# An encoder kernel: the first head's weights loaded a stage earlier, and another loop order in the output projection's first tile

**Trace summary.** How to read it: one execution, slowest core, us unless ns; L and a number is a source line. 1 busy time by engine, 2 the same in 40 slices (tenths; PEclk the granted TensorE clock), 3 DMA queues, 4 the chain that set the end, 5 groups by cost and what they waited for, 6 DMA issues and landing times. The chain is left out here.

```text
span 1732.8 us, 21770 instructions
## 1 busy us (share of the span) xinstructions
PE 1489.6 (86%) x7021; PEld 1137.6 (66%) x7021; DVE 1046.9 (60%) x1535; ACT 777.2 (45%) x1344; POOL 356.7 (21%) x415
## 2 busy tenths in 40 slices
PE   5997994899999769977999999957984699999980
PEld 4786564789999648844777777723662577777760
DVE  4551893467777743155776776639346677777754
ACT  4334862256565652034655655512113255555530
POOL 2000001211111000021333433411010243443330
PEclk9998996999999989998999999976997799999995
DMA  5000003101000032087899999939023599999957
GB/s 196 27 26 1 1 1 96 37 1 37 1 1 1 1 117 94 1 305 279 314 356 368 368 359 365 344 138 377 1 107 136 181 355 364 366 373 365 368 189 296
DMA packets 87686, 316.92 MB, mean 183 GB/s; under 512 B 23180, under 2 KB 41269, under 8 KB 60478
## 3 DMA queue, kind: packets, MB, share of 16 engines
q1 hardware_dynamic: 58527, 211.10, 33.6%
q10 hardware_dynamic: 9792, 71.31, 10.3%
q0 software_dynamic: 19296, 33.60, 5.2%
HBM read 298.12 MB, written 54.53 MB: 204 GB/s over the span
## 5 line engine op out<-in xcount | busy, mean ns | idle before, releaser
L88 DVE TENSOR_TENSOR w_lo_e<-w_raw,w_hi_e 128x2048 fp32r<-128x2048 f32 x128 | 289.9, 2304 | 61.8 <-ACT w_hi_e L1701 61.8
L1664 PE MATMUL ps<-w,hiddenT_e 128*128 128x512 f32 x512 | 234.2, 600 | 8.5 <-DVE hiddenT_e L1759 8.5
L1701 ACT ACTIVATE w_hi_e<-w_raw 128x2048 fp32r<-128x2048 f32 x122 | 228.0, 1928 | 0.0
L1684 PE MATMUL ps<-w_hi_e,xT_hi_e 128*128 128x512 f32 x512 | 206.8, 404 | 0.0
L1684 PE MATMUL ps<-w_hi_e,xT_lo_e 128*128 128x512 f32 x512 | 200.8, 392 | 0.0
L1684 PE MATMUL ps<-w_lo_e,xT_hi_e 128*128 128x512 f32 x512 | 200.1, 391 | 0.0
L1664 PEld LDWEIGHTS ps<-w,hiddenT_e 128*128 128x128 f32 x512 | 98.2, 192 | 108.1 <-issue 103.3
L1609 POOL DMA_INDIRECT y_rows<-y_block_e,scatter_rows x64 | 65.0, 1016 | 346.7 <-DVE y_block_e L1764 312.3
L1712 ACT ACTIVATE y_block_e<-ps 128x512 f32<-128x512 f32 x64 | 38.2, 597 | 213.0 <-PE ps L1664 213.0
L88 DVE TENSOR_TENSOR xT_lo_e<-ps,xT_hi_e 128x512 fp32r<-128x512 f32 x132 | 85.0, 686 | 58.4 <-ACT xT_hi_e L1707 58.4
L898 PE MATMUL ps<-w_qkv_hi,hT_mix_hi 128*128 128x384 f32 x256 | 91.4, 357 | 26.5 <-DVE w_qkv_lo L88 26.5
(11 more groups left out here) (328 smaller groups left out, 2936.6 us busy)
## 6 DMA issues: line engine op xcount, KB each, us to landing
w_raw<-in_expert_w SPq DMA_DIRECT2D x128, 1024.0 KB, 11.4
w<-in_expert_w ACTq DMA_DIRECT2D x60, 1024.0 KB, 10.1
h_rows<-h_ffn SPq DMA_DIRECT2D x16, 512.0 KB, 8.3
y_by_token_mix<-y_rows SPq DMA_DIRECT2D x8, 1024.0 KB, 12.6
w_fourier_dft<-fourier_rows SPq DMA_DIRECT2D x4, 2048.0 KB, 25.1
y_by_token<-y_rows ACTq DMA_DIRECT2D x8, 1024.0 KB, 9.9
w_qkv_raw<-in_w_in SPq DMA_DIRECT2D x12, 512.0 KB, 5.5
w_ssd_raw<-in_w_in SPq DMA_DIRECT2D x5, 1024.0 KB, 5.7
```

The source lines that it names most:

```text
L88: return e.tensor_tensor(out=out, in0=a, in1=b, op=op)
L1664: last = nc.tensor.matmul(g.ps[:, 5 + half, :], hT[:, j, :], w2s[:, s, j, half * HALF:(half + 1) * HALF], start=j == 0, stop=j == 1)
L1684: last = nc.tensor.matmul(g.ps[:, s, :], a[:, s, j, :], b[s][:, :, j, :], start=j == 0 and n == 0, stop=j == KT - 1 and n == 2)
L1701: nc.scalar.activation(wh[s][:, n, :, :], raw[:, s, n, :, :], ACT.Copy).then_inc(whr, 1)
```

**Starting point.**

| | us |
|---|---|
| median of 3 runs | 1733.91 (1732.31 to 1734.73) |
| profiled execution, its time | 1734.62 |
| its span in the trace | 1732.8 |
| TensorE busy in the span | 1489.6 (86%) |
| VectorE busy | 1046.9 (60%) |
| ScalarE busy | 777.2 (45%) |
| `attention`, first load issued to the last write of `mixed` | 277.2 to 630.8 |
| `project_out`, from its first load issued | 631.7 |

**Reference program.**

```python
def diff_ssd_mixer(h, w_in, ...):
    proj = h @ w_in
    q, k, v, z, xbc, dt_raw = jnp.split(proj, SPLIT_POINTS, axis=-1)
    q = rmsnorm(q.reshape(b, s, N_DIFF_HEADS, 2, DIFF_QK_DIM), q_norm)
    k = rmsnorm(k.reshape(b, s, N_DIFF_HEADS, 2, DIFF_QK_DIM), k_norm)
    v = v.reshape(b, s, N_DIFF_HEADS, DIFF_V_DIM)
    ...
    attn = diff_attention(q, k, v, lam, subln, lambda_init)
    ssd = ssd_mixer(z, xbc, dt_raw, ...)
    mixed = jnp.concatenate([attn.astype(h.dtype), ssd.astype(h.dtype)], axis=-1)
    return mixed @ w_out
```

**Modification.** The raw buffer of head 0's weights is allocated outside both stages, at the address that `attention` gave it, which in the scan is the part of `xbcT` that holds the first three channel tiles; the scan reads tiles 4 and 5. SyncE issues the three loads in the scan, on a semaphore of its own, and `attention` no longer issues them. The table `negdist` is loaded first in `attention`. In `project_out` token tile 0 runs both column halves of a weight chunk before the next chunk; the transposes of tile 1 come after chunk 3 instead of between the halves, those of tile 2 after the last chunk.

```diff
-def ssd_scan(nc, g, xbcT, xs, mixed, draw):
+def ssd_scan(nc, g, xbcT, xs, mixed, draw, first_qkv):
...
+        w_qkv = io["w_in"][0].rearrange("(p j) n -> p j n", j=KT)
         with nc.Block() as block:
+            @block.sync
+            def _(sp):
+                for n in range(3):
+                    sp.dma_start(first_qkv[:, n], w_qkv[:, :, n * HALF:n * HALF + P]).then_inc(g.first_qkv_loaded, 16)
+
...
-def attention(nc, g, hT, low, mixed):
+def attention(nc, g, hT, low, mixed, raw):
...
-        raw = sb("w_qkv_raw", [P, 3, KT, P])
+        sb("w_qkv_raw_space", [P, 3, KT, P])
...
-                for h in range(HEADS):
-                    if h:
-                        sp.wait_ge(wlr, 3 * h)
+                sp.dma_start(dist[:], io["c_negdist"]).then_inc(dl, 16)
+                for h in range(1, HEADS):
+                    sp.wait_ge(wlr, 3 * h)
                     for n in range(3):
                         sp.dma_start(raw[:, n], w_in[:, :, h * P + n * HALF:h * P + n * HALF + P]).then_inc(wl, 16)
-                    if h == 0:
-                        sp.dma_start(dist[:], io["c_negdist"]).then_inc(dl, 16)
...
-                    act.wait_ge(wl, 48 * (h + 1))
+                    if h == 0:
+                        act.wait_ge(g.first_qkv_loaded, 48)
+                    else:
+                        act.wait_ge(wl, 48 * h)
...
+                    def products(j, half):
+                        n = slice(half * HALF, (half + 1) * HALF)
+                        for m, (a, b) in enumerate(((srcT, w_hi), (srcT, w_lo), (low, w_hi))):
+                            last = nc.tensor.matmul(g.ps[:, 4 + 2 * (t % 2) + half, :], a[:, j, t * P:(t + 1) * P], b[:, j, n],
+                                                    start=j == 0 and m == 0, stop=j == KT - 1 and m == 2)
+                        return last
+
+                    if t == 0:
+                        for j in range(KT):
+                            pe.wait_ge(wlr, j + 1)
+                            for half in range(2):
+                                last = products(j, half)
+                            if j == 3:
+                                transposes(1)
+                        last.then_inc(pr, 1)
+                        transposes(2)
+                        continue
                     for half in range(2):
-                        n = slice(half * HALF, (half + 1) * HALF)
                         for j in range(KT):
-                            if t == 0 and half == 0:
-                                pe.wait_ge(wlr, j + 1)
...
+                            last = products(j, half)
...
+            first_qkv = nc.alloc_sbuf_tensor_at("w_qkv_raw", [P, 3, KT, P], F32, offset=-(-nc.sbuf_base // 32) * 32)
...
```

More of the change, by code:

```diff
@@ L565, in _ @@
                 conv(5)
-def ssd_scan(nc, g, xbcT, xs, mixed, draw):
+def ssd_scan(nc, g, xbcT, xs, mixed, draw, first_qkv):
+    io = g.io
     NC = T
@@ L999, in _ @@
                     if i == 3:
-                        act.wait_ge(wl, 96)
+                        act.wait_ge(wl, 48)
                         for n in range(3):
@@ L1187, in _ @@
                     wait(pe, xa, t - 1)
+                    def products(j, half):
[14 more added lines that the diff above has]
+                        continue
                     for half in range(2):
-                        n = slice(half * HALF, (half + 1) * HALF)
                         for j in range(KT):
-                            if t == 0 and half == 0:
-                                pe.wait_ge(wlr, j + 1)
-                            for m, (a, b) in enumerate(((srcT, w_hi), (srcT, w_lo), (low, w_hi))):
-                                last = nc.tensor.matmul(g.ps[:, 4 + 2 * (t % 2) + half, :], a[:, j, t * P:(t + 1) * P], b[:, j, n],
-                                                        start=j == 0 and m == 0, stop=j == KT - 1 and m == 2)
+                            last = products(j, half)
                         if t < 4:
@@ L2225, in build @@
         g.norm_inputs_loaded = [[g.sem(f"{n}_loaded_ffn{layer}") for n in ("gain", "router", "router_bias")] for layer in range(2)]
+        g.first_qkv_loaded = g.sem("first_w_qkv_loaded")
         g.h_stored = [g.sem(f"h_stored_{n}") for n in range(2)]
@@ L2240, in build @@
                 with stage(nc):
-                    ssd_scan(nc, g, xbcT, xs, mixed, draw)
+                    ssd_scan(nc, g, xbcT, xs, mixed, draw, first_qkv)
             with stage(nc):
-                attention(nc, g, hT, low, mixed)
+                attention(nc, g, hT, low, mixed, first_qkv)
             low_space.__exit__(None, None, None)
```

**Outcome.** New time over old: 0.9922, so faster.

The changed kernel takes 1720.88 us (median of 4 runs, 1720.32 to 1725.20), the kernel before 1734.06 us (4 runs, 1732.31 to 1734.73): 13.2 us less, a ratio of 0.9922 with a 95% interval of 0.9907 to 0.9936. The profiled execution took 1720.32 us, its span is 1718.5 us against 1732.8 us.

The account below looks back on a forecast made before the run. TensorE was taken to wait for weights in two places with nothing else left to run, so time removed there moves everything behind it: 1733.9 - 8.4 - 2.2 = 1723.3 us, range 1721.2 to 1725.8.

Parts of the forecast that it names:

- two terms: Opening of attention, -8.4 us, and output projection's first token tile, -2.2 us: TensorE's waits for weights removed.
- The loads: Opening of attention: head 0's weights already there, ScalarE starts where the load issue starts now; -8.4 us.
- The projection's first tile: Output projection, token tile 0: two halves per chunk fill the wait for the next weight chunk; -2.2 us.
- The fear of a lower clock: Output projection's 81.5 us: granted clock 1.00 to 0.83, 16.7 us more, kernel 1740 us; given little, slower 0.02.
- the two places: Head 0's weights at attention's opening and the output projection, where TensorE waits for weights; -8.4 and -2.2 us.

Follow-up runs that it names:

- a kernel with the same attention: Only the output projection's first tile changed against the kernel before, loads left in attention: 1732.11 us (12 runs), ratio 0.9980.
- second comparison: The changed kernel run again with nothing else altered, against 17 runs of the kernel before: 1723.26 us (6 runs), ratio 0.9927.

**Why the prediction was right in its two terms and wrong in its range.**

**The main cause.** The time fell because two waits for weights on TensorE's path are gone, 8.44 and 2.53 us of the 14.3 us between the two traces. The larger is at the opening of `attention`, where every engine waited for three loads issued only then. In the trace the first projection matmul follows the stage's opening by 5.79 us instead of 14.23 us, and with the early loads alone the kernel took 1727.3 us against 1735.4 us, 8.1 us less. The smaller is in the output projection's first token tile, where TensorE waited for each next chunk of weights; with its new order alone the kernel took 1732.1 us, 3.3 us less.

**The loads: right.** It was forecast that ScalarE would start at the opening, with the 5.75 us from there to the first matmul left as they are, in which the weights are split into high and low parts, for 8.4 us. Measured were 8.44 us. A little was taken back behind: from the second token tile on, score tiles of heads 0 and 1 stand 8.0 us nearer to the opening than in the trace before, as full clock came 4.95 us behind the first projection matmul and not 3.68 us.

**The projection's first tile: right, a little small.** It was forecast that two column halves per chunk fill the waits for the next chunk, for 2.2 us. From the tile's first matmul to the transposes of tile 2 it went from 16.26 to 13.73 us, 2.53 us; with the clock rising 3.9 us behind the first matmul in both orders it is 2.3 us.

**The fear of a lower clock: rightly held small.** It was feared that without the waits the granted clock of the output projection would fall from 1.00 to 0.83. It is 1.00 behind the first tile, as before.

**The step that failed: everything outside the two places was put at nothing, and the range left too little room for it.** The sum took 10.6 us off and its range went down to 12.7 us off; no reason for that width was given, and the three runs of the kernel before that were at hand lay within 2.4 us. Measured were 13.2 us less (four runs with four, ratio 0.9922, 0.9907 to 0.9936). In the two traces 10.97 us lie in the two places, which alone would have given 1723.1 us, inside the range; 3.33 us lie outside them. There TensorE's granted clock falls to its lower level, 1.2 GHz, for some 3 us behind short idle times in some executions and not in others. The profiled execution of the kernel before had two such dips, of 1.5 and 1.7 us, in stretches that the change does not touch; both ran without them in a kernel with the same attention. Seventeen more runs of the kernel before lay between 1730.8 and 1738.4 us, and the changed kernel's ten between 1718.6 and 1725.2 us.

A second comparison, six runs with seventeen, gave 12.1 us less (0.9927, 0.9910 to 0.9944), and the two parts alone add up to 11.4 us. Its 1723.3 us is the number forecast, by luck: the kernel before stood at 1735.4 us there and not at the 1733.9 us that the sum started from.

The Trainium skill, page "TensorE: Matmul & The Clock Gate", section "What's actually happening", says that one kernel can run different numbers of its first matmuls at the lower clock from run to run. The traces agree, though they are of different kernels with the same instructions in this tile: in the old order the first output tile reached full clock 3.87 and 4.78 us behind its first matmul, in the new one 3.51, 3.88, 3.91 and 5.25 us.

**What stays open.** Whether the whole gains some tenths to 1 us more than the 11.0 us of its two terms was not settled: the interval holds 11.0 us in the second comparison and just misses it in the first (11.1 to 16.1 us). Between the first projection matmul and the first output matmul, where the matmuls are the same, the three traces with all loads early took 345.5 to 345.9 us and the three with a load at the opening 347.1 to 347.7 us. The difference is one of clock dips, and no run here decides whether the early loads make them rarer or chance did. Behind the output projection's first tile no such order shows: 1076.6 and 1078.3 us in two traces of the changed kernel, 1078.0 us before.

**What to carry to other kernels.**

Where a stage opens with a load that only reads inputs, look for bytes of the stage before that are already dead, and issue the load there: here nearly the whole time from issue to first use came off, 8.44 of 8.48 us. Move every load of the group: with one of the three left behind, 4.8 of the 8.4 us were lost. Where the first tile eats weights chunk by chunk as they are prepared, run all the work that a chunk allows before the next. When a forecast is within 1% of a time of this kind, follow the same instructions through both traces, book as the change only what lies where the code differs, and look at the other stretches in several traces of each kernel before calling them chance.

**What the runs showed of the hardware.**

A TensorE idle time of 1.90 us was followed by some 3.2 us at half the granted clock in one execution and by none in another, with the same instructions before and after it; the same held for one of 2.19 us. These two dips cost 1.5 and 1.7 us, in stretches where TensorE is the limit. Runs of one kernel spread over 7.6 us, and broadly, the lower the mean granted clock the longer they took, 1730.8 and 1731.4 us at 0.935 and 1735.9 to 1738.2 us at 0.927 to 0.928. The old loop order was less sensitive to when the clock rises: with the rise 0.9 us later its first tile took 0.25 us more (16.01 to 16.26 us), since slow matmuls there fill waits (no wait shows between chunks until full clock, some 0.3 us at each one behind it), while the new order, without waits, took 0.64 us more with the rise 1.35 us later (13.70 to 14.34 us).
